# Splitting off a quarter of the weight subtractions to another engine, and merging two store semaphores, in a streaming encoder layer

## The chip, the cores and the metric

The kernel runs on one core of one Trainium2 chip. A core has TensorE (matrix products), VectorE and ScalarE (elementwise work), GpSimd (elementwise work and indirect transfers), SyncE, which here only issues transfers, and 16 DMA engines. The metric is the device time of one execution in microseconds; a median of several runs is given.

## The reference

One layer of a hybrid encoder works on 1024 frames, 16 meta tokens and 32 further frames. The parts that matter here, cut from the reference:

```python
u = x @ w_in                                  # q, k, v of branches A and B, gates
oa = window_attention_prompt(qa, ka, va, sinks)
ob = stick_breaking_prompt(qb, kb, vb)
mix = (sigmoid(ga) * (oa @ w_oa) + sigmoid(gb) * (ob @ w_ob)) @ w_out
h = layer_norm(ALPHA * x + mix, ln1_g, ln1_b)
# 32 experts in 4 groups, 2 experts for each row, blocks of 128 rows of one expert
yb = (silu(xblk @ w_gate[e]) * (xblk @ w_up[e])) @ w_down[e]
y = layer_norm(ALPHA * h + sum_of_two(yb, gates), ln2_g, ln2_b)
```

The outputs are y and the new rows of keys and values of both branches.

## The kernel before

Each operand of the large products is split into a rounded part `_hi` (fp32r, written by ScalarE) and the rest `_lo` (operand minus `_hi`, written by VectorE), and three products hi*hi, hi*lo and lo*hi are summed in PSUM. Each engine runs its own instruction list in order; the lists are tied by semaphores. There is no planner: the order on every engine is written out by hand.

The stages are: the combined projection, with branch A's attention woven in (stage A); branch B's stick-breaking attention (stage B); gates and mixing; the output projection with the first normalisation and the routing; the MoE loop; the collection of the results with the second normalisation.

**The border between stages A and B.** SyncE stores the tails of branch A's values and keys, `vat` and `kat` (80 KB each), early in stage A (lines 367 and 369, semaphore `a_stored`, 16 for each store). When the last projected chunk is in SBUF it stores all of branch B's keys and values, `kvb` (4224 KB, line 374), and fills the tail of the DRAM table `y_rows` with finite numbers (8192 KB, line 376); both count on `stored`. It waits for these two (line 379) before it loads cached rows over the chunks that they read. Stage B's staging writes over the SBUF chunks that held branch A's keys and values, so ScalarE (line 978) and VectorE (line 1335) wait for `vat` and `kat` ahead of it. Behind its wait ScalarE has the table load (line 980), `stage_kq(0)` and everything of stage B; VectorE has `stage_rest`; TensorE's first scores (line 632) wait for what both have staged (`b_lokq`). A further store onto `stored`, `tok_table`, comes much later, and GpSimd waits for all three (line 1689).

**The MoE loop.** The blocks are numbered b; an expert e has one block or more. Its weights are three thirds (gate and up for half the hidden width, the same for the other half, down), each 128x4096 in SBUF (`e_raw`, `e_hi`, `e_lo`), single-buffered. SyncE loads a third in two pieces when TensorE has used the third of the expert before. ScalarE rounds each third in four quarters of 128x1024 (`round_third`, line 1142, counts `e_hi`); VectorE subtracts in four quarters (`rest_third`, line 1574, counts `e_split`, 12 an expert). TensorE's `block_mm` waits for the quarter that it is about to use: lines 874 to 876 are the gate and up products of the two halves, lines 890 to 892 the down products.

In a new expert's block VectorE's list (`new_expert`, line 1599) is: third 0, third 1, `hidden(0)` (line 1582, writes `hid` from ScalarE's silu in SBUF and a product in PSUM), a quarter of third 2, `rest_h(0)` (line 1594, `hb_lo`), a quarter, `hidden(1)`, two quarters, `rest_h(1)`, `rest_x` (line 1588, `xb_lo` of the next block). TensorE transposes `hid` (line 858) ahead of the sixth step of half 1 and ahead of the second step of the down product. ScalarE's list is: third 0, the results of the block before, third 1, `silu(0)`, two quarters of third 2, `round_h(0)` (line 1157, `hb_hi`), two quarters, `silu(1)`, `round_x` (line 1152), `round_h(1)`. If an expert has further blocks, `more_blocks` runs the same without the weights. GpSimd fetches the rows of the next block (`fetch`: two one-element operations at line 1731, a copy of indices at line 1740, an indirect transfer at line 1744), each time behind TensorE's transposition of the block before (line 852).

Of the kernel before, what the change touches and what calls it, by code (L numbers as in the profile page):

```python
# [33 lines left out]
AWIN = 128  # L34
# [101 lines left out]
def build(nc, io):  # L136
    with ExitStack() as ctx:
# [210 lines left out]
        def _(sp):  # L348
# [13 lines left out]
            for k in range(2, NCH):  # L362
                sp.wait_ge(s("u_mm"), 3 * (k - 1))
                sp.dma_start(wraw[k % 2][:], io["w_u"][CHUNKS[k]]).then_inc(s(f"w_in{k % 2}"), 16)
                if k == FIRST + 1:
                    sp.wait_ge(s("u_out"), 3)
                    sp.dma_start(io["vat"], U[:, C_VA, SEQ - AWIN:MET]).then_inc(s("a_stored"), 16)
                    sp.wait_ge(s("rope_done"), 3)
                    sp.dma_start(io["kat"], U[:, C_KA, SEQ - AWIN:MET]).then_inc(s("a_stored"), 16)
                    sp.dma_start(ck_a[:], io["ck_a"]).then_inc(s("cache_in"), 16)  # L370
                    sp.dma_start(cv_a[:], io["cv_a"]).then_inc(s("cache_in"), 16)
# [6 lines left out]

            sp.wait_ge(s("stored"), 16 * 2)
            sp.wait_ge(s("cache_in"), 16 * 2)  # L380
# [58 lines left out]
            for t in range(NTL):  # L439
                M = rows_of(t)  # L440
                sp.wait_ge(s("out_done"), t + 1)
                sp.dma_start(io["y"][P * t:P * t + M, :], on[t % 2][0:M, :]).then_inc(s(f"y_out{t % 2}"), 16)
            sp.wait_ge(s("stored"), 16 * 3)
            sp.wait_ge(s("a_stored"), 16 * 2)
            sp.wait_ge(s("y_out0"), 16 * ((NTL + 1) // 2))
# [4 lines left out]
        def _(pe):  # L450
# [410 lines left out]
            def block_mm(b, e, first):  # L861
                for half in range(2):
                    if not first:
                        pe.wait_ge(s("hid"), 2 * (b - 1) + (half + 1))
                    for k in range(KD):
                        if half == 0 and k == 0:
                            pe.wait_ge(s("xb_split"), 2 * b + 2)
                        if half == 1 and k == 5:
                            turn_h(b, 0)
                        if k % 2 == 0:  # L870
                            q = k // 2
                            pe.wait_ge(s("e_split"), 12 * e + (4 * half + q + 1))
                        o, c = ps[:, half, :], slice(2 * HH * k, 2 * HH * k + 2 * HH)
                        pe.matmul(o, xb_hi[:, k, :], e_hi[half][:, c], start=k == 0, stop=False)  # L874
                        pe.matmul(o, xb_hi[:, k, :], e_lo[half][:, c], start=False, stop=False)  # L875
                        last = pe.matmul(o, xb_lo[:, k, :], e_hi[half][:, c], start=False, stop=k == KD - 1)  # L876
                        if k in (3, 7):
                            last.then_inc(s(f"w_used{half}"), 1)
# [3 lines left out]
                for k in range(4):  # L882
                    if k == 1:
                        turn_h(b, 1)
                    if k % 2 == 0:
                        pe.wait_ge(s("hb_split"), 2 * b + (k // 2 + 1))
                    pe.wait_ge(s("e_split"), 12 * e + (8 + k + 1))
                    for c in range(2):
# [17 lines left out]
        def _(act):  # L906
# [70 lines left out]
            act.wait_ge(s("a_out"), NUA + 1)  # L977
            act.wait_ge(s("a_stored"), 16 * 2)

# [66 lines left out]
            act.wait_ge(s("b_out"), NT * PAIRS)  # L1046
            act.wait_ge(s("stored"), 16 * 2)
            act.activation(oa_hi[:, :, 0:LIVE], U[:, C_QA:C_QA + 4, 0:LIVE], ACT.Copy).then_inc(s("oa_hi"), 1)
# [168 lines left out]
        def _(dve):  # L1217
# [116 lines left out]
            dve.wait_ge(s("a_out"), NUA + 1)  # L1334
            dve.wait_ge(s("a_stored"), 16 * 2)

# [232 lines left out]

            def rest_third(n, e, pieces=range(4)):  # L1570
                for q in pieces:
                    dve.wait_ge(s("e_hi"), 12 * e + (4 * n + q + 1))
                    c = slice(PIECE * q, PIECE * q + PIECE)
                    dve.tensor_tensor(e_lo[n][:, c], e_raw[n][:, c], as_f32(e_hi[n][:, c]), ALU.subtract  # L1574
                                      ).then_inc(s("e_split"), 1)
# [23 lines left out]
            def new_expert(b, e):  # L1599
# [4 lines left out]
                rest_h(0, b)  # L1604
                rest_third(2, e, range(1, 2))
                hidden(1, b, False)
                rest_third(2, e, range(2, 4))
                rest_h(1, b)
                rest_x(b + 1)

# [59 lines left out]
        def _(pool):  # L1670
# [17 lines left out]
            pool.wait_ge(s("pool_step"), 1)  # L1688
            pool.wait_ge(s("stored"), 16 * 3)

# [42 lines left out]
            def fetch(b, first):  # L1733

                if not first:
# [10 lines left out]
                                        ).then_inc(s("x_got"), 16)  # L1746

            def more_blocks(e, b):
                last = pool.value_load(last_blk[0:1, bass.ds(e, 1)], min_val=0, max_val=MAXBLK - 1)
# [4 lines left out]
            pool.wait_ge(s("tokens"), 2)  # L1754
            fetch(0, True)
            pool.wait_ge(s("plan"), 3)
            fetch(1, False)
            more_blocks(0, 0)
            with pool.Fori(1, NE) as e:
                b = pool.value_load(last_blk[0:1, bass.ds(e - 1, 1)], min_val=0, max_val=MAXBLK - 2) + 1  # L1760
                fetch(b + 1, False)
                more_blocks(e, b)
            nb = pool.value_load(last_blk[0:1, NE - 1:NE], min_val=NE - 1, max_val=MAXBLK - 1) + 1
# [111 lines left out]
```

## Time and profile before

| | |
|---|---|
| median of 3 runs | 1825.58 us (1820.71 to 1827.15) |
| profiled execution, its own time | 1827.15 us |
| its span, first to last instruction | 1825.4 us |
| mean granted TensorE clock | 0.943 |
| busy share TensorE, VectorE, ScalarE, GpSimd | 90%, 62%, 48%, 14% |
| stage B | about 312 to 520 us |
| MoE loop | about 996 to 1742 us |

A row of a timeline gives the start in microseconds from the span's start, the duration, the engine, the line of the kernel, the operation, what it writes and reads, and in brackets how long the engine had been idle before it and what released it. "x4" behind a row means that four neighbouring instructions were merged into it. SPq is SyncE's queue; the duration of its rows is that of issuing a transfer. A row of a table of stretches gives the stretch and its length, then the busy time (and number of instructions) of TensorE's products, TensorE's weight loads (PEld), VectorE, ScalarE and GpSimd, then the granted TensorE clock as a share of 2.4 GHz, the share of the DMA engines' time that was used, and GB/s.

### The profile page before, as it was taken

To read this page: it belongs to the slowest core of one execution; us is meant where nothing else is said; L and a number is where in the kernel's file an instruction comes from. 1 tells how busy PE (TensorE), PEld (TensorE's weight loads), DVE (VectorE), ACT (ScalarE), POOL (GpSimd) and SP (SyncE) were. 2 spreads that over 40 slices of the span, in tenths; PEclk is the share of its full clock that TensorE was granted. 3 is DMA by queue.
4 is the path that set the end of the run, shared out by engine and by line. 5 is a ranking of instruction groups with operands and counts; after the bars stand their busy time and mean duration, and the time that the engine had idled before them with its cause. 6 is when DMAs were issued, how large, how long until landed. Compare 5 with 4: busy or idle time off the path is not lost. (4 is left out here: it accounts for less than half of the span.)

```text
span 1825.4 us, 27916 instructions
## 1 busy us (share of the span) xinstructions
PE 1634.4 (90%) x9539; PEld 1374.9 (75%) x9540; DVE 1139.5 (62%) x1815; ACT 870.8 (48%) x1354; POOL 259.8 (14%) x282
## 2 busy tenths in 40 slices
PE   8999999988979999978992999999999999999900
PEld 8988888666669999976871778887777887777700
DVE  3466564788752222225888684468886666888856
ACT  3134444666641111113223584467885565878822
POOL 0000000000000000002553111112111111121156
PEclk9999999799889999999995999999999999999955
DMA  4101001600001111114215886769997587999853
GB/s 183 53 24 36 24 24 73 242 1 2 1 36 35 63 40 34 57 56 159 81 50 167 314 330 215 266 251 402 389 406 260 201 332 291 381 401 398 335 173 123
DMA packets 60303, 315.37 MB, mean 173 GB/s; under 512 B 7553, under 2 KB 8337, under 8 KB 35665
## 3 DMA queue, kind: packets, MB, share of 16 engines
q1 hardware_dynamic: 45536, 263.26, 38.0%
q0 software_dynamic: 8944, 30.31, 5.1%
q10 hardware_dynamic: 5760, 20.97, 2.8%
q8 instruction: 40, 0.66, 0.2%
q14 instruction: 23, 0.18, 0.0%
HBM read 271.86 MB, written 42.66 MB: 172 GB/s over the span
## 5 line engine op out<-in xcount | busy, mean ns | idle before, releaser
L1574 DVE TENSOR_TENSOR we_lo<-we_raw,we_hi 128x1024 fp32r<-128x1024 f32 x384 | 449.0, 1218 | 53.7 <-ACT we_hi L1142 53.7
L1142 ACT ACTIVATE we_hi<-we_raw 128x1024 fp32r<-128x1024 f32 x384 | 377.8, 1048 | 71.9 <-issue 42.2
L874 PE MATMUL ps<-we_hi,xb_hi 128*128 128x512 f32 x640 | 257.8, 403 | 5.8 <-DVE we_lo L1574 3.7
L876 PE MATMUL ps<-we_hi,xb_lo 128*128 128x512 f32 x640 | 251.6, 393 | 0.0
L875 PE MATMUL ps<-we_lo,xb_hi 128*128 128x512 f32 x640 | 251.2, 393 | 0.0
L456 PE MATMUL ps<-xT_hi,win_hi 128*128 128x358 f32 (+1 forms) x432 | 145.2, 336 | 8.3 <-DVE win_lo L1234 8.3
L874 PEld LDWEIGHTS ps<-we_hi,xb_hi 128*128 128x128 f32 x640 | 121.1, 189 | 41.1 <-DVE we_lo L1574 13.3
L457 PE MATMUL ps<-xT_lo,win_hi 128*128 128x358 f32 (+1 forms) x432 | 141.3, 327 | 0.0
L876 PEld LDWEIGHTS ps<-we_hi,xb_lo 128*128 128x128 f32 x640 | 121.0, 189 | 26.8
L458 PE MATMUL ps<-xT_hi,win_lo 128*128 128x358 f32 (+1 forms) x432 | 141.0, 326 | 0.0
L875 PEld LDWEIGHTS ps<-we_lo,xb_hi 128*128 128x128 f32 x640 | 121.3, 189 | 23.0
L890 PE MATMUL ps<-we_hi,hb_hi 128*128 128x512 f32 x320 | 136.2, 426 | 0.1
L772 PE MATMUL ps<-xT_hi,wmix_hi 128*128 128x352 f32 x384 | 126.6, 330 | 6.6 <-DVE wmix_lo L1395 6.6
L1731 POOL TENSOR_TENSOR tick<-const 1x1 f32<-1x1 f32 x82 | 43.8, 535 | 614.6 <-PE ps L852 578.4
L892 PE MATMUL ps<-we_hi,hb_lo 128*128 128x512 f32 x320 | 126.5, 395 | 0.0
L891 PE MATMUL ps<-we_lo,hb_hi 128*128 128x512 f32 x320 | 126.1, 394 | 0.0
L773 PE MATMUL ps<-xT_lo,wmix_hi 128*128 128x352 f32 x384 | 124.9, 325 | 0.0
L774 PE MATMUL ps<-xT_hi,wmix_lo 128*128 128x352 f32 x384 | 124.8, 325 | 0.0
L1582 DVE TENSOR_TENSOR hid<-sg,ps 128x256 f32<-128x256 f32 x80 | 33.4, 418 | 102.7 <-ACT sg L1146 102.7
L456 PEld LDWEIGHTS ps<-xT_hi,win_hi 128*128 128x128 f32 x432 | 81.7, 189 | 9.2 <-DVE win_lo L1234 8.0
L918 ACT ACTIVATE U<-ps 128x358 f32<-128x358 f32 (+1 forms) x54 | 25.3, 469 | 121.9 <-PE ps L458 121.5
L457 PEld LDWEIGHTS ps<-xT_lo,win_hi 128*128 128x128 f32 x432 | 81.8, 189 | 0.4
(308 smaller groups left out, 3217.4 us busy)
## 6 DMA issues: line engine op xcount, KB each, us to landing
we_raw<-w_moe SPq DMA_DIRECT2D x192, 1024.0 KB, 7.9
y_rows<-yb ACTq DMA_DIRECT2D x40, 512.0 KB, 7.9
wmix_raw<-w_mix SPq DMA_DIRECT2D x24, 512.0 KB, 3.4
win_raw<-w_u SPq DMA_DIRECT2D x18, 512.0 KB, 3.4
y_rows<-U SPq DMA_DIRECT2D x1, 8192.0 KB, 33.6
xT_raw<-xT SPq DMA_DIRECT2D x8, 536.0 KB, 8.3
kvb<-U SPq DMA_DIRECT2D x1, 4224.0 KB, 13.3
wout_raw<-w_out SPq DMA_DIRECT2D x8, 512.0 KB, 11.2
```

The source lines that it names most:

```text
L456: pe.matmul(o, whi[n][:, kk, :], xh[:, kk, a:b], start=kk == 0, stop=False)
L457: pe.matmul(o, whi[n][:, kk, :], xl[:, kk, a:b], start=False, stop=False)
L458: return pe.matmul(o, wlo[n][:, kk, :], xh[:, kk, a:b], start=False, stop=kk == KD - 1)
L772: pe.matmul(o, ghi[n][:, k, :], hi, start=first, stop=False)
L874: pe.matmul(o, xb_hi[:, k, :], e_hi[half][:, c], start=k == 0, stop=False)
L875: pe.matmul(o, xb_hi[:, k, :], e_lo[half][:, c], start=False, stop=False)
L876: last = pe.matmul(o, xb_lo[:, k, :], e_hi[half][:, c], start=False, stop=k == KD - 1)
L890: pe.matmul(o, hb_hi[:, k, :], e_hi[2][:, cols], start=k == 0, stop=False)
L891: pe.matmul(o, hb_hi[:, k, :], e_lo[2][:, cols], start=False, stop=False)
L892: last = pe.matmul(o, hb_lo[:, k, :], e_hi[2][:, cols], start=False, stop=k == 3)
L1142: act.activation(e_hi[n][:, c], e_raw[n][:, c], ACT.Copy).then_inc(s("e_hi"), 1)
L1574: dve.tensor_tensor(e_lo[n][:, c], e_raw[n][:, c], as_f32(e_hi[n][:, c]), ALU.subtract).then_inc(s("e_split"), 1)
```

## The change

Two things are done. First, of the four quarters of each third the fourth is taken from VectorE and given to GpSimd, three an expert, in a new function `rest_last`, which counts on a new semaphore `e_split3`; `e_split` now counts nine an expert, and TensorE waits for one or the other. In VectorE's list the quarters of third 2 stand differently, and `rest_x` goes ahead of `rest_h(1)`. Second, the semaphore `a_stored` is gone: `vat` and `kat` count on `stored`, and all waits on either are renumbered.

```diff
                     sp.wait_ge(s("u_out"), 3)
-                    sp.dma_start(io["vat"], U[:, C_VA, SEQ - AWIN:MET]).then_inc(s("a_stored"), 16)
+                    sp.dma_start(io["vat"], U[:, C_VA, SEQ - AWIN:MET]).then_inc(s("stored"), 16)
                     sp.wait_ge(s("rope_done"), 3)
-                    sp.dma_start(io["kat"], U[:, C_KA, SEQ - AWIN:MET]).then_inc(s("a_stored"), 16)
+                    sp.dma_start(io["kat"], U[:, C_KA, SEQ - AWIN:MET]).then_inc(s("stored"), 16)
...
-            sp.wait_ge(s("stored"), 16 * 2)
+            sp.wait_ge(s("stored"), 16 * 4)
...
-            sp.wait_ge(s("stored"), 16 * 3)
-            sp.wait_ge(s("a_stored"), 16 * 2)
+            sp.wait_ge(s("stored"), 16 * 5)
...
                             q = k // 2
-                            pe.wait_ge(s("e_split"), 12 * e + (4 * half + q + 1))
+                            if q < 3:
+                                pe.wait_ge(s("e_split"), 9 * e + (3 * half + q + 1))
+                            else:
+                                pe.wait_ge(s("e_split3"), 3 * e + (half + 1))
...
-                    pe.wait_ge(s("e_split"), 12 * e + (8 + k + 1))
+                    if k < 3:
+                        pe.wait_ge(s("e_split"), 9 * e + (6 + k + 1))
+                    else:
+                        pe.wait_ge(s("e_split3"), 3 * e + 3)
...
             act.wait_ge(s("a_out"), NUA + 1)
-            act.wait_ge(s("a_stored"), 16 * 2)
+            act.wait_ge(s("stored"), 16 * 4)
...
             act.wait_ge(s("b_out"), NT * PAIRS)
-            act.wait_ge(s("stored"), 16 * 2)
+            act.wait_ge(s("stored"), 16 * 4)
...
             dve.wait_ge(s("a_out"), NUA + 1)
-            dve.wait_ge(s("a_stored"), 16 * 2)
+            dve.wait_ge(s("stored"), 16 * 4)
...
-            def rest_third(n, e, pieces=range(4)):
+            def rest_third(n, e, pieces=range(3)):
...
                 rest_third(2, e, range(1))
                 rest_h(0, b)
-                rest_third(2, e, range(1, 2))
+                rest_third(2, e, range(1, 3))
                 hidden(1, b, False)
-                rest_third(2, e, range(2, 4))
+                rest_x(b + 1)
                 rest_h(1, b)
-                rest_x(b + 1)
...
-            pool.wait_ge(s("stored"), 16 * 3)
+            pool.wait_ge(s("stored"), 16 * 5)
...
+            def rest_last(n, e):
+
+                pool.wait_ge(s("e_hi"), 12 * e + (4 * n + 4))
+                c = slice(3 * PIECE, 4 * PIECE)
+                pool.tensor_tensor(e_lo[n][:, c], e_raw[n][:, c], as_f32(e_hi[n][:, c]), ALU.subtract
+                                   ).then_inc(s("e_split3"), 1)
+
...
             fetch(0, True)
+            for n in range(3):
+                rest_last(n, 0)
             pool.wait_ge(s("plan"), 3)
             fetch(1, False)
             more_blocks(0, 0)
             with pool.Fori(1, NE) as e:
                 b = pool.value_load(last_blk[0:1, bass.ds(e - 1, 1)], min_val=0, max_val=MAXBLK - 2) + 1
                 fetch(b + 1, False)
+                rest_last(0, e)
+                rest_last(1, e)
+                rest_last(2, e)
                 more_blocks(e, b)
```

## Rows read from the trace of the kernel before

**Rows 1.** The page's first part: busy time, share of the span, instructions.
```profile
PE 1634.4 (90%) x9539; PEld 1374.9 (75%) x9540; DVE 1139.5 (62%) x1815; ACT 870.8 (48%) x1354; POOL 259.8 (14%) x282
```

**Rows 2.** Timeline of SyncE's queue, 296 to 360 us.
```profile
312.08 0.65 SPq L376 DMA_DIRECT2D y_rows<-U  x1
345.75 0.33 SPq L382 DMA_DIRECT2D cv_b<-cv_b  x1
```

**Rows 3.** Timelines of ScalarE and of TensorE at the start of stage B.
```profile
312.15 1.28 ACT L980 ACT_TABLE_LOAD   x1 [0.81 <-DVE U L1317]
...
317.06 0.34 PE L632 MATMUL ps<-kh,qh 64*128 64x144 f32 x2 [2.88 <-DVE ql L1346]
```

**Rows 4.** Timeline of ScalarE over a block of the MoE loop.
```profile
1296.00 3.91 ACT L1142 ACTIVATE we_hi<-we_raw 128x1024 fp32r<-128x1024 f32 x4 [1.53 <-issue]
...
1301.43 3.91 ACT L1142 ACTIVATE we_hi<-we_raw 128x1024 fp32r<-128x1024 f32 x4 [0.56 <-ACT yb L1133]
...
1308.02 0.38 ACT L1157 ACTIVATE hb_hi<-ps 128x256 fp32r<-128x256 f32 x1 [0.51 <-PE ps L858]
1308.30 2.00 ACT L1142 ACTIVATE we_hi<-we_raw 128x1024 fp32r<-128x1024 f32 x2
...
1314.50 3.91 ACT L1142 ACTIVATE we_hi<-we_raw 128x1024 fp32r<-128x1024 f32 x4 [1.51 <-issue]
```

**Rows 5.** Timeline of TensorE over the same block and the next one's start.
```profile
1298.37 0.50 PE L874 MATMUL ps<-we_hi,xb_hi 128*128 128x512 f32 x1
...
1302.60 0.39 PE L874 MATMUL ps<-we_hi,xb_hi 128*128 128x512 f32 x1
...
1307.54 0.44 PE L858 MATMUL ps<-const,hid 128*128 128x128 f32 x2
...
1312.18 0.38 PE L858 MATMUL ps<-const,hid 128*128 128x128 f32 x2
...
1316.87 0.50 PE L874 MATMUL ps<-we_hi,xb_hi 128*128 128x512 f32 x1
```

**Rows 6.** Timeline of VectorE over the same block.
```profile
1297.09 4.63 DVE L1574 TENSOR_TENSOR we_lo<-we_raw,we_hi 128x1024 fp32r<-128x1024 f32 x4 [0.71 <-ACT we_hi L1142]
1302.53 4.63 DVE L1574 TENSOR_TENSOR we_lo<-we_raw,we_hi 128x1024 fp32r<-128x1024 f32 x4 [0.81 <-ACT we_hi L1142]
1307.08 0.41 DVE L1582 TENSOR_TENSOR hid<-sg,ps 128x256 f32<-128x256 f32 x1
...
1310.69 0.42 DVE L1582 TENSOR_TENSOR hid<-sg,ps 128x256 f32<-128x256 f32 x1 [0.60 <-ACT sg L1146]
1311.03 2.35 DVE L1574 TENSOR_TENSOR we_lo<-we_raw,we_hi 128x1024 fp32r<-128x1024 f32 x2
```

**Rows 7.** Table of stretches, at the start of stage B.
```profile
318.00:320.00 2.00, 2.00 (x14) 1.67 (x14) 1.40 (x4) 1.50 (x4) 0.00 (x0) 0.61 1.03 418
```

**Rows 8.** Timelines of GpSimd and VectorE, 846 to 850 us, in the stage before.
```profile
846.26 2.40 POOL L1702 TENSOR_TENSOR hkeep<-hkeep,g 128x1024 f32<-128x1024 f32 x1 [1.36 <-ACT hkeep L1099]
847.16 2.58 DVE L1438 TENSOR_TENSOR ms_lo<-mT,ms_hi 128x1024 fp32r<-128x1024 f32 x1 [3.27 <-ACT ms_hi L1084]
848.74 3.21 POOL L1719 TENSOR_TENSOR hkeep<-hkeep,b 128x1024 f32<-128x1024 f32 x1
```

**Rows 9.** Timeline of GpSimd in the same MoE block.
```profile
1311.17 1.12 POOL L1731 TENSOR_TENSOR tick<-const 1x1 f32<-1x1 f32 x1 [14.50 <-PE ps L852]
1312.24 1.18 POOL L1740 COPY idx<-tokens 128x1 int32 x1
```

**Rows 10.** TensorE behind two gaps (timeline), and a stretch behind each.
```profile
852.01 1.09 PE L792 MATMUL ps<-const,hkeep 128*128 128x128 f32 x8 [1.86 <-POOL hkeep L1719]
...
852.00:854.00 2.00, 1.99 (x13) 1.82 (x14) 0.00 (x0) 0.86 (x2) 0.00 (x0) 1.00 0.64 240
...
1023.95 0.50 PE L874 MATMUL ps<-we_hi,xb_hi 128*128 128x512 f32 x1 [3.73 <-DVE we_lo L1574]
...
1025.00:1026.00 1.00, 1.00 (x4) 0.81 (x3) 1.00 (x2) 1.00 (x2) 0.00 (x0) 0.50 0.95 385
```

## The prediction, made before the change was run

> **What bounds the kernel now.** I read the page first: TensorE is busy 90% of the span, so the question is where it idles or will be made to [rows 1]. The change touches two places. The first is the border between the two attention stages. The queue of SyncE issues two large stores there, `kvb` and the filling of `y_rows`; the filling goes out at 312.08 and the next transfer of that queue, which waits for both stores, only at 345.75, so both have landed at 345.7 and not before [rows 2]. Meanwhile ScalarE begins stage B at 312.15 with its table load, and TensorE has its first scores at 317.06 [rows 3]: today the two stores cost nothing, because stage B runs over them. The second place is the MoE loop. I took two consecutive blocks of one expert each, which repeat to 0.01 us: one begins at 1298.37 and the next at 1316.87, a period of 18.50 [rows 5]. The views of ScalarE and VectorE over the same stretch show the chain that starts a block: ScalarE rounds the first quarter of the new weights, VectorE subtracts it, TensorE begins 0.06 later [rows 4 to 6]. Behind that start TensorE is gapless but for about 0.2 at the transposition at 1307.54, which waits for `hid` behind eight subtractions on VectorE [rows 5, 6].
>
> **Part 1: the merged semaphore.** `vat` and `kat` now count on `stored`, and ScalarE and VectorE wait ahead of stage B for `stored` >= 64, not for `a_stored` >= 32. Sixty-four is all four stores: `vat`, `kat`, and also `kvb` and the filling. So ScalarE, in whose queue the table load and all of `stage_kq(0)` stand behind this wait, starts at 345.75 instead of 312.15: 345.75 - 312.15 = **33.6 us** [rows 2, 3]. VectorE's `stage_rest` stands behind the same wait, and TensorE needs both (`b_lokq`); what it can do alone, the small transpositions of values before 317.06, is over after some two microseconds. Nothing later absorbs it: loads of the next stage wait for stage B's own end. The other renumbered waits (the fourth of SyncE, the one ahead of the mixing, GpSimd's five) ask for what they asked for before, so they cost nothing.
>
> TensorE's clock: today it is granted full at the first scores and 0.61 over 318 to 320 [rows 7], as the level falls from 2.4 to 1.2 GHz after the 2.88 gap. A mean of 0.61 over those 2 us is full speed to 318.4 and half after it, so 1.4 us of scores ran at full. Behind 33.6 us of idle time they would run at the lower level from the start: at most 1.4 more. It could also rise sooner. I take +0.5, between -5 and +1.4.
>
> **Part 2: a quarter of the subtractions goes to GpSimd.** Each new expert has 12 subtractions of 128x1024. Nine stay on VectorE, at 1.22 for one and 1.14 apart in a row of them (4 in 4.63) [rows 6]; the last quarter of each third goes to GpSimd. What such an operation costs there, and what it does to its neighbour, one place of the trace shows. GpSimd multiplies 128x1024 in 2.40. VectorE's subtraction of just this kind, started 0.90 into it, lasts 2.58 and ends 1.08 behind GpSimd's end; GpSimd's next one, issued meanwhile, lasts 3.21 and ends 2.21 behind VectorE's [rows 8]. So the two never overlap: each waits for the other's end, then 2.21 on GpSimd or 1.08 on VectorE. The first to ask gets it: GpSimd's one-element operation started at 1311.17, 0.14 into a VectorE subtraction, ends at 1312.29, ahead of the second subtraction of that pair; its next operation, which starts after that second one, waits it out (1.18) [rows 6, 9].
>
> In the Trainium skill, SBUF — State Buffer, "SBUF: two separate sides", the port pair that the two engines share is described as an exclusive lock held for the whole instruction, for VectorE operations with two inputs in SBUF too. The rows show this with 2.58 for 1.22. By that rule the sum is the one below; if only the 2.40 of the operation counted and nothing were locked, it would be that of the rival "no lock".
>
> Now the block of 18.50, hand-laid with zero at TensorE's first matmul (1298.37). ScalarE's times keep their distances [rows 4].
> - Third 0: VectorE does three quarters to 2.21 (-1.28 + 1.22 + 2 x 1.14). The fourth is rounded at 1.54; GpSimd gets in at 2.21 and ends at 4.42. TensorE wants it at 4.23 (1302.60 [rows 5]): 0.2 of waiting and 0.1 of restart.
> - Third 1: rounded from 4.11 on; VectorE is let in at 4.42 and does 5.50, 6.63, 7.77. GpSimd asks at 7.05, gets in at 7.77, ends at 9.98. `hid` of half 0 has an input in PSUM, which I take as free of the lock; it ends at 8.1 instead of 9.12, so the 0.2 ahead of the transposition is won back. TensorE wants the last quarter at about 10.2: in time.
> - Third 2: VectorE's first quarter waits to 9.98, ends at 11.06; `hb_lo` to 11.4; second quarter 11.3 to 12.5. ScalarE has rounded the last quarter at about 12.1 (its pair starts 0.28 behind the start of `hb_hi`, 1308.30 against 1308.02, and takes 2.00). GpSimd asks at 12.2, VectorE's third quarter would start at 12.4. GpSimd is first: 12.5 to 14.7. VectorE's third quarter then ends at 15.8, and `hid` of half 1, queued behind it, at 16.1, where today it ends at 12.74 (1310.69 + 0.42) [rows 6].
> - TensorE wants that `hid` at 13.81 (1312.18 [rows 5]), with the shift of 0.1 at 13.9. It comes at 16.2: **2.3 of waiting and 0.1 to 0.2 of restart**. From there both of its followers run as before: TensorE 4.7 to the next block, and ScalarE `hb_hi`, 1.51 of issue, the first quarter, VectorE 1.22, also 4.7 [rows 4 to 6]. `rest_x` ahead of `rest_h` costs nothing: `hb_lo` then ends at 17.7, and TensorE wants it at 18.0.
>
> Period 16.2 + 4.7 = 20.9 to 21.0 against 18.50: **+2.45 a block**. Blocks that follow a second block of an expert start earlier against TensorE; laid the same way their GpSimd request is 0.3 ahead of VectorE's third quarter and the stall is as long. The loop runs over experts 1 to 31, each with one such block: 31 x 2.45 = **76 us**. `fetch` on GpSimd slips behind the last subtraction by about 1 to 2 us and has more than 4 of slack in a longer period: nothing. For expert 0 the three subtractions on GpSimd hold up the quarters that stand ahead of `rest_x(0)`: about +1, and `fetch(1)` behind them up to +1; I take +1.5.
>
> The waits of TensorE on `e_split3` are as many as before; nothing. Clock in the stalls: behind a gap of 1.86 the grant stayed at 1.00, one of 3.73 was followed by 0.50 [rows 10]. The stall's idle time is 2.1, nearer the first; I take no fall. If each were followed by a stretch at half as long as the gap of 3.73 was (some 3.6 us), it would add 1.8 a block, 31 x 1.8 = 56. For the race in third 2 the bounds are 2.45 and, if VectorE goes first, 0.1 to 0.2 a block.
>
> **Sum.** The profiled execution took 1827.15 (span 1825.4), 1.6 above the median of 1825.58. 1827.15 + 33.6 + 0.5 + 76 + 1.5 = 1938.8; against the median 1937.2. I say **1938** (+6.2%), own range 1926 to 1950.
>
> **Rivals.**
> - VectorE goes first in third 2. My margin is only 0.2 us, and both sides are sums of six durations. Then `hid` comes at 13.9, GpSimd's turn hides behind it, and a block costs +0.1 to +0.2, 31 of them 3 to 6: 1827 + 34 + 6 = 1867. Where some blocks fall one way and some the other, the time lies between 1867 and 1938.
> - No lock between these two forms. Then the fourth quarters come in time and only the 0.2 at the first transposition is won: 31 x 0.2 = 6. 1827 + 34 - 6 = 1855. Against it stand 2.58 and 3.21 for 1.22 and 2.40 [rows 8].
> - The clock falls in every stall: 1938 + 56 = 1994. For it, one gap of 2.88 in a thinly loaded stage was followed by a fall [rows 3, 7]; against it, 1.86 in a dense stage was not [rows 10].
> - The other side, not slower: the relief of VectorE pays for the border. It would have to give back 33.6 - 9.1 = 24.5 us, 0.8 for each of 31 blocks, from the point where a block takes 17.7. The start of a block hangs on ScalarE and one subtraction (4.7 behind `hb_hi`'s transposition), which the change leaves alone, so 0.2 is to be had; with 0.8 and no lock it would be about 1836 at best.
> - The change doesn't delay stage B: only if the stores landed before 312, which the transfer that waits for them to 345.75 excludes [rows 2]; under 0.01.
>
> **How the numbers follow.** Forecast 0.60; VectorE first, or mixed, 0.20; clock 0.09; no lock 0.07; something between or beyond, mostly a stall of another length, 0.03; not slower 0.01. The time is that of the likeliest. The range of 8 in 10 runs from 1852, which takes in the first two rivals, to 1962, the own range with a fall of the clock in a fifth of the stalls; outside are the 0.09 of the clock and the ends of the others. All cases but the last carry the 33.6, so slower has 0.98. A difference of under 0.5% (9 us) is about what a measurement of this kernel can't tell from none.
>
> **What would show it.** ScalarE's table load should stand at about 345.8, released by the DMA of `y_rows`, and the first scores at about 350.7. In the MoE loop VectorE's `we_lo` should number 288 and GpSimd's 96, with GpSimd at 2.4 to 3.5 each and some of VectorE's lengthened to over 2; the period of single blocks 20.9; the wait of TensorE on `hid` at half 1 some 2.1 us, 31 times. I am wrong if the table load stays at 312, if neither engine's subtractions lengthen, or if the third quarter of third 2 starts ahead of GpSimd's.

## The result, and the profile after

The changed kernel takes 1924.11 us in the median of four runs (1923.86 to 1931.53); the kernel before, on the same chip, 1826.37 (1820.71 to 1827.28). The ratio is 1.0551, with a 95% interval of 1.0526 to 1.0575: slower by some 98 us. The profiled execution took 1927.98 us (span 1926.2), 100.8 more than that of before. The forecast was 1938. The kernel before alone spreads from 1813.26 to 1830.13 us over 29 runs, with a mean granted clock of 0.951 in the shortest and 0.941 in the longest, so a difference of a few microseconds between two medians is not read here.

The page's first part of the kernel after, to be read beside [rows 1]:

```profile
PE 1651.0 (86%) x9539; PEld 1390.4 (72%) x9540; DVE 1144.0 (59%) x1719; ACT 872.0 (45%) x1354; POOL 502.0 (26%) x378
```

VectorE has 96 instructions fewer and is not less busy (1144.0 against 1139.5 us); GpSimd has 96 more, and 242 us more. That is the first sign that the work was not relieved but stretched. The groups of `we_lo` on both engines (count, busy time and mean ns of one, then what ended the idle time) say it outright, first the one group of before, all on VectorE, then the two of after:

```profile
L1574 DVE TENSOR_TENSOR we_lo<-we_raw,we_hi 128x1024 fp32r<-128x1024 f32 x384 | 449.0, 1218 | 53.7 <-ACT we_hi L1142 53.7
```

```profile
L1579 DVE TENSOR_TENSOR we_lo<-we_raw,we_hi 128x1024 fp32r<-128x1024 f32 x288 | 450.0, 1607 | 121.8 <-ACT we_hi L1147 111.9 <-issue 8.6
L1756 POOL TENSOR_TENSOR we_lo<-we_raw,we_hi 128x1024 fp32r<-128x1024 f32 x96 | 277.3, 2889 | 292.7 <-ACT we_hi L1147 292.6
```

The border between the stages, from the timelines of SyncE's queue, ScalarE and TensorE after (compare [rows 2, 3]):

```profile
313.35 0.65 SPq L376 DMA_DIRECT2D y_rows<-U  x1
...
345.58 1.28 ACT L985 ACT_TABLE_LOAD   x1 [32.97 <-DMA y_rows<-U]
...
350.49 0.49 PE L631 MATMUL ps<-kh,qh 64*128 64x144 f32 x2 [35.03 <-DVE ql L1351]
```

The table load waits 33 us for the filling of `y_rows`, and the first scores come 33.43 us later than before. Not all of that is the border: SyncE issued the filling 1.27 us later than before (313.35 against 312.08), since stage A ended later in this profile. The wait itself is 32.97 where it was 0.81, so 32.2. The granted clock then, in the table of stretches after, and for comparison a stretch of before:

```profile
350.00:352.00 2.00, 1.51 (x10) 1.27 (x10) 0.43 (x1) 0.84 (x1) 0.00 (x0) 0.50 0.19 39
...
358.00:360.00 2.00, 2.00 (x16) 1.22 (x16) 1.97 (x3) 1.27 (x3) 0.00 (x0) 0.75 0.00 0
360.00:362.00 2.00, 1.74 (x18) 1.29 (x20) 2.00 (x4) 1.13 (x4) 0.00 (x0) 1.00 0.00 0
```

```profile
338.00:340.00 2.00, 2.00 (x17) 1.43 (x18) 1.20 (x3) 1.78 (x3) 0.00 (x0) 0.77 1.01 406
```

TensorE runs at the lower level (1.2 GHz) for the first 8.5 us of stage B; before, the same code had 1.4 us at full and then about 20 at half. From its first scores to ScalarE's first operation behind stage B (521.46 before, 551.55 after) the stage had 44.1 us at the lower level and took 201.1 us, before 49.4 and 204.4. So the kernel is 33.4 us late at the first scores and 30.3 at `hid` of the first MoE block.

In the MoE loop I follow one mark through all 40 blocks, `hid` of half 1 on VectorE. From block 1 to block 39 it takes 762.5 us, 694.2 before: +68.3, and +1.7 from block 0 to 1. So 33.4 - 3.1 + 1.7 + 68.3 and 0.5 behind it make the 100.8. Now the stall that I had forecast, in the list of waits (total us, number, longest us; 22 of the 31 blocks that begin an expert inside the loop have it) and on TensorE's timeline over four blocks:

```profile
PE ps L857 <- DVE hid L1587: 48.0, 22, 2.2
```

```profile
1688.30 0.44 PE L857 MATMUL ps<-const,hid 128*128 128x128 f32 x2 [2.16 <-DVE hid L1587]
...
1693.04 0.50 PE L876 MATMUL ps<-we_hi,xb_hi 128*128 128x512 f32 x1
...
1697.58 0.50 PE L876 MATMUL ps<-we_hi,xb_hi 128*128 128x512 f32 x1 [0.16 <-POOL we_lo L1756]
...
1702.50 0.38 PE L857 MATMUL ps<-const,hid 128*128 128x128 f32 x2
...
1709.40 0.44 PE L857 MATMUL ps<-const,hid 128*128 128x128 f32 x2 [2.17 <-DVE hid L1587]
...
1715.40 0.39 PE L876 MATMUL ps<-we_hi,xb_hi 128*128 128x512 f32 x1
...
1724.26 0.38 PE L857 MATMUL ps<-const,hid 128*128 128x128 f32 x2
...
1728.85 0.38 PE L857 MATMUL ps<-const,hid 128*128 128x128 f32 x2
...
1733.54 0.50 PE L876 MATMUL ps<-we_hi,xb_hi 128*128 128x512 f32 x1
...
1742.98 0.38 PE L857 MATMUL ps<-const,hid 128*128 128x128 f32 x2
...
1749.89 0.44 PE L857 MATMUL ps<-const,hid 128*128 128x128 f32 x2 [2.19 <-DVE hid L1587]
...
1754.64 0.50 PE L876 MATMUL ps<-we_hi,xb_hi 128*128 128x512 f32 x1
```

L857 is the transposition of `hid`; L876 at 1693.04, 1715.40, 1733.54 and 1754.64 is the first product of a block; at 1697.58 it is the one that waits for third 0's last quarter. The transposition at 1728.85 waits for nothing. The three blocks that begin at 1693.04, 1715.40 and 1733.54 last 22.36, 18.14 and 21.10 us, against 18.50 each before [rows 5]; blocks that follow one another as single blocks of an expert repeat this cycle of three. Two things make it. The first is in the table of stretches: the gap that ends at 1709.40 is followed by a fall of the granted clock, and the gap of the same length that ends at 1749.89 isn't.

```profile
1708.00:1710.00 2.00, 0.60 (x4) 0.56 (x5) 2.00 (x4) 0.12 (x1) 1.38 (x3) 1.00 0.68 283
1710.00:1712.00 2.00, 2.00 (x8) 1.55 (x7) 0.88 (x2) 0.48 (x2) 0.99 (x1) 0.67 0.14 45
1712.00:1714.00 2.00, 2.00 (x7) 1.51 (x6) 1.13 (x1) 2.00 (x3) 0.00 (x0) 0.50 0.80 289
...
1750.00:1752.00 2.00, 2.00 (x10) 1.58 (x11) 1.37 (x3) 0.38 (x1) 1.02 (x2) 1.00 0.50 209
```

Behind 12 of the 22 stalls TensorE runs at 1.2 GHz for 3.4 us, which puts 1.26 us more between the stall and the next block's start (6.00 against 4.74). The second thing is who gets in first in third 2. VectorE, GpSimd and ScalarE, in the block with a stall and in the one after it:

```profile
1700.80 0.41 DVE L1587 TENSOR_TENSOR hid<-sg,ps 128x256 f32<-128x256 f32 x1
...
1704.49 4.53 DVE L1579 TENSOR_TENSOR we_lo<-we_raw,we_hi 128x1024 fp32r<-128x1024 f32 x2
1708.94 0.41 DVE L1587 TENSOR_TENSOR hid<-sg,ps 128x256 f32<-128x256 f32 x1
...
1721.91 0.41 DVE L1587 TENSOR_TENSOR hid<-sg,ps 128x256 f32<-128x256 f32 x1
...
1725.59 2.34 DVE L1579 TENSOR_TENSOR we_lo<-we_raw,we_hi 128x1024 fp32r<-128x1024 f32 x2
1727.86 0.40 DVE L1587 TENSOR_TENSOR hid<-sg,ps 128x256 f32<-128x256 f32 x1
```

```profile
1700.08 3.06 POOL L1756 TENSOR_TENSOR we_lo<-we_raw,we_hi 128x1024 fp32r<-128x1024 f32 x1 [2.56 <-ACT we_hi L1147]
1705.27 2.66 POOL L1756 TENSOR_TENSOR we_lo<-we_raw,we_hi 128x1024 fp32r<-128x1024 f32 x1 [2.13 <-ACT we_hi L1147]
...
1727.04 3.17 POOL L1756 TENSOR_TENSOR we_lo<-we_raw,we_hi 128x1024 fp32r<-128x1024 f32 x1 [2.79 <-ACT we_hi L1147]
```

```profile
1703.20 2.00 ACT L1147 ACTIVATE we_hi<-we_raw 128x1024 fp32r<-128x1024 f32 x2
...
1724.96 2.00 ACT L1147 ACTIVATE we_hi<-we_raw 128x1024 fp32r<-128x1024 f32 x2
```

Count from `hid` of half 0 (1700.80 and 1721.91). VectorE's pair starts at +3.69 and +3.68, so its third quarter wants to start at +4.83 both times (1.14 later). ScalarE's last pair of roundings stands behind `hb_hi`, and that behind TensorE's transposition: it starts at +2.40 in the first block and at +3.05 in the second, where TensorE is late from the fall. GpSimd therefore asks at +4.47 in the first, gets in ahead of the third quarter, and the pair lasts 4.53 us instead of 2.34; in the second it asks at +5.13, comes too late, waits itself (3.17), and `hid` is there in time. In the Trainium skill, SBUF — State Buffer, "Who interferes with whom", this is the sentence that issue order and not the shape of the operation decides who blocks; these rows agree, with 0.36 us to the one side and 0.30 to the other. All 31 blocks go by it: counted in the same way, GpSimd asks 0.33 to 0.39 us ahead of the third quarter in the 22 blocks with the stall, and 0.28 to 0.46 us behind its start in the nine without.

That a fall is what makes the next block free of the stall was first only a pattern: of the 12 falls eight were followed by a block of a new expert, and all eight had no stall; three fell before a second block of an expert, one in the last. The ninth block without a stall is block 1, the loop's first; it begins behind 5.36 us of idle TensorE, and its first 2.8 us run at the lower level. The last two experiments test the pattern.

### The profile page after: what moved, and what is told of

Its sections match the earlier page's. It is cut to its first block, busy times and chain, and to the rows that moved or that the text cites. A ratio compares the mean times of both kernels' runs of the same rounds, so it can differ in the third digit from the quotient of the medians.

```text
span 1926.2 us, 27915 instructions
## 1 busy us (share of the span) xinstructions
PE 1651.0 (86%) x9539; PEld 1390.4 (72%) x9540; DVE 1144.0 (59%) x1719; ACT 872.0 (45%) x1354; POOL 502.0 (26%) x378
## 4 chain that ended last, share of the span: by engine, by line
PE 38%; DVE 10%; issue 10%; ACT 9%; POOL 3%; DMA 2%; ACTq 2%; DVEq 0%; SPq 0%; POOLq 0%
ACT we_hi L1147 6%; DVE we_lo L1579 5%; PE ps L771 5%; PE ps L772 5%; PE ps L773 5%; PE ps L876 4%; PE ps L878 3%; PE ps L877 3%; PE ps L895 2%; PE ps L897 2%; PE ps L896 2%; ACT yb L1138 1%; PE ps L827 1%; PE ps L829 1%; PE ps L828 1%
## 5 line engine op out<-in xcount | busy, mean ns | idle before, releaser
L1579 DVE TENSOR_TENSOR we_lo<-we_raw,we_hi 128x1024 fp32r<-128x1024 f32 x288 | 450.0, 1607 | 121.8 <-ACT we_hi L1147 111.9
L1756 POOL TENSOR_TENSOR we_lo<-we_raw,we_hi 128x1024 fp32r<-128x1024 f32 x96 | 277.3, 2889 | 292.7 <-ACT we_hi L1147 292.6
L876 PE MATMUL ps<-we_hi,xb_hi 128*128 128x512 f32 x640 | 259.2, 405 | 11.9 <-DVE we_lo L1579 5.5
L876 PEld LDWEIGHTS ps<-we_hi,xb_hi 128*128 128x128 f32 x640 | 121.0, 189 | 51.0 <-DVE we_lo L1579 13.5
L895 PE MATMUL ps<-we_hi,hb_hi 128*128 128x512 f32 x320 | 140.8, 440 | 0.0
L897 PE MATMUL ps<-we_hi,hb_lo 128*128 128x512 f32 x320 | 134.0, 419 | 0.0
L896 PE MATMUL ps<-we_lo,hb_hi 128*128 128x512 f32 x320 | 133.5, 417 | 0.0
L1162 ACT ACTIVATE hb_hi<-ps 128x256 fp32r<-128x256 f32 x80 | 30.8, 385 | 130.7 <-PE ps L857 130.7
## 6 DMA issues: line engine op xcount, KB each, us to landing
y_rows<-U SPq DMA_DIRECT2D x1, 8192.0 KB, 32.2
```

The costliest lines, as they stand in the source:

```text
L895: pe.matmul(o, hb_hi[:, k, :], e_hi[2][:, cols], start=k == 0, stop=False)
L897: last = pe.matmul(o, hb_lo[:, k, :], e_hi[2][:, cols], start=False, stop=k == 3)
L1756: pool.tensor_tensor(e_lo[n][:, c], e_raw[n][:, c], as_f32(e_hi[n][:, c]), ALU.subtract).then_inc(s("e_split3"), 1)
```

## The experiments

The first eight kernels stand against runs of before with a median of 1819.6 us (four kernels) and 1819.0 (four), the last two against 1826.05.

### One part alone

**merge_only**: the kernel before with the merged semaphore and its renumbered waits, nothing in the MoE loop.

> The kernel before with the merged semaphore alone. Theory (the border costs the landing of the two large stores, and the two parts of the change add up): ScalarE's table load at 345.6, net cost at the end of the stage 29 to 33 us, so 1855 to 1860 us. Rival (the parts interact, and the border costs little without the new load on GpSimd): within 5 us of the kernel before.

1852.49 us, ratio 1.0168 (1.0123 to 1.0213): +32.9 between the medians, though only +25.9 between the two profiled executions, because stage B took 197.1 us in this one (33.3 of them at the lower level) and 204.4 in that of before. The net cost is at the upper end of the 29 to 33 us that I had expected. Its timeline of ScalarE shows the same wait, and the MoE loop has its 18.50 again:

```profile
345.15 1.28 ACT L979 ACT_TABLE_LOAD   x1 [33.00 <-DMA y_rows<-U]
```

**split_only**: the changed kernel with `a_stored` kept as it was.

> The changed kernel with a_stored kept as before, so only the work moved to GpSimd. Theory (two engines exclude each other on these subtractions, and GpSimd wins the race in third 2 in about 22 of 31 blocks): 1826 + 71 = 1897 us, between 1890 and 1902, with the same 22 stalls on hid of about 2.2 us. Rival (the parts interact): far from 1826 + 71, below 1880 or above 1910.

1888.52 us, ratio 1.0373 (1.0321 to 1.0424): +68.9, with the same blocks of 21.1, 21.6 and 18.9 us from `hid` to `hid`. That is a little under the 1890 to 1902 that I had expected from a kernel before of 1826; here it stood at 1819.6. 32.9 + 68.9 = 101.8, against some 98 for both: within their intervals the two parts add up. The table load waits as little as before, and starts 1.28 us later, as the issue of the filling did in the changed kernel:

```profile
313.43 1.28 ACT L986 ACT_TABLE_LOAD   x1 [0.81 <-DVE U L1323]
```

**three_stores**: merge_only, but the filling of `y_rows` counts on a semaphore of its own, for which only those wait who waited for it before. Stage B waits for three stores. The cut is shown against merge_only.

```diff
-   U[:, C_KB:C_KB + 1, 0:D].to_broadcast([P, MAXBLK - NE, D])).then_inc(s("stored"), 16)
+   U[:, C_KB:C_KB + 1, 0:D].to_broadcast([P, MAXBLK - NE, D])).then_inc(s("filled"), 16)
...
-            act.wait_ge(s("stored"), 16 * 4)
+            act.wait_ge(s("stored"), 16 * 3)
```

> The merged semaphore alone, but the filling of y_rows counts on a semaphore of its own, so the border waits for vat, kat and kvb and no more for the 8 MB. Theory (the price is the landing of the last store waited for): kvb lands 12.4 to 13.3 us behind its issue, so 12 to 13 us at the border, 1828 to 1836. Rival (a wait behind any large store costs the queue's whole traffic): 1850 or more, as merge_only.

1831.81 us, ratio 1.0057 (1.0033 to 1.0081): +12.8. The table load now waits for the other store:

```profile
324.35 1.28 ACT L981 ACT_TABLE_LOAD   x1 [12.52 <-DMA kvb<-U]
```

So of the 33 us some 12.5 are `kvb`'s and the rest the filling's; the wait lasts until the last store that the number covers.

**order_only**: the kernel before with nothing but VectorE's new order.

```diff
                 rest_h(0, b)
-                rest_third(2, e, range(1, 2))
+                rest_third(2, e, range(1, 3))
                 hidden(1, b, False)
-                rest_third(2, e, range(2, 4))
-                rest_h(1, b)
+                rest_third(2, e, range(3, 4))
                 rest_x(b + 1)
+                rest_h(1, b)
```

> The kernel before with VectorE's new order alone (third quarter of third 2 ahead of hidden(1), rest_x ahead of rest_h(1)), all twelve subtractions on VectorE. Theory: hid comes 0.5 later, inside 1.1 of slack, but hb_lo then ends at about 16.0 in the block where TensorE wants it at 15.5, so some 0.4 to 0.5 a single block: +9 to +15 us, 1829 to 1835. Rival (the order costs nothing, as my prediction said): within 4 us of the kernel before.

1822.88 us in ten runs, ratio 1.0006 (0.9984 to 1.0028): not to be told from no change. My expectation of +9 to +15 us fell. The wait that I had expected is there,

```profile
1314.50 0.49 PE L890 MATMUL ps<-we_hi,hb_hi 128*128 128x512 f32 x1 [0.38 <-DVE hb_lo L1594]
```

but the blocks still repeat at 18.50: the 0.38 us is taken from the idle time ahead of the next block, which starts when ScalarE and VectorE have its first quarter, not when TensorE is ready.

### The race in third 2

**split_hid_first**: split_only with `hidden(1)` ahead of the third quarter.

```diff
-                rest_third(2, e, range(1, 3))
+                rest_third(2, e, range(1, 2))
                 hidden(1, b, False)
+                rest_third(2, e, range(2, 3))
                 rest_x(b + 1)
```

> split_only with hidden(1) moved ahead of the third quarter of third 2 in VectorE's list, GpSimd's work unchanged. Theory (the loss is that hid stands behind a subtraction that is locked out): hid comes at 12.9 in the block and no more stalls TensorE; the third quarter ends at 15.8 against 15.5 wanted, so at most 0.3 to 0.7 a block is left: 1835 to 1850 us, though GpSimd's three operations last as long as before. Rival (the loss is that GpSimd's quarters come late, whatever VectorE's order): 1890 to 1900 us.

1877.45 us, ratio 1.0275 (1.023 to 1.0319). The wait for `hid` is gone, but the gain that I had expected is not there. The result lies between the 1835 to 1850 that I had expected and the 1890 to 1900 of the rival, so neither was right. The list of waits names what took its place, 31 times, and VectorE's timeline shows why:

```profile
PE ps L896 <- DVE hb_lo L1600: 51.1, 31, 2.1
```

```profile
1664.24 2.82 DVE L1580 TENSOR_TENSOR we_lo<-we_raw,we_hi 128x1024 fp32r<-128x1024 f32 x1
1666.98 1.28 DVE L1594 TENSOR_TENSOR xb_lo<-ps,xb_hi 128x512 fp32r<-128x512 f32 x2
1668.17 0.41 DVE L1600 TENSOR_TENSOR hb_lo<-ps,hb_hi 128x256 fp32r<-128x256 f32 x1
```

The third quarter is still blocked by GpSimd (2.82 for 1.22 us), and `hb_lo`, now behind it and behind `xb_lo`, is late in place of `hid`. Single blocks repeat at 19.68 us, where three of the cycle in split_only take 61.6, 20.5 each. GpSimd still goes first, and VectorE's new order mostly changed which of its results came late.

**split_gps_waits**: split_only, where GpSimd's subtraction of third 2 waits until `hid` of half 1 is written, so that VectorE is first in every block.

```diff
+                pool.wait_ge(s("hid"), 2 * b + 2)
                 rest_last(2, e)
```

> split_only with GpSimd's last subtraction of a block made to wait for hid of half 1 first, so VectorE goes first in every block. Theory (the race): the wait on hid is gone, GpSimd's operation runs from about 14 to 16.2 in the block and TensorE wants it at 17: a block of 18.6 to 19.2, so 1832 to 1848 us. Rival (GpSimd's quarters are simply late for TensorE): the later start makes it worse, 1900 us or more.

1839.54 us in ten runs, ratio 1.0087 (1.0062 to 1.0111). No wait for `hid` is left on TensorE's products, and single blocks repeat at 18.92, as `hid` of half 1 and GpSimd's subtraction behind it show:

```profile
1719.89 0.41 DVE L1588 TENSOR_TENSOR hid<-sg,ps 128x256 f32<-128x256 f32 x1
...
1738.81 0.41 DVE L1588 TENSOR_TENSOR hid<-sg,ps 128x256 f32<-128x256 f32 x1
```

```profile
1739.37 2.40 POOL L1757 TENSOR_TENSOR we_lo<-we_raw,we_hi 128x1024 fp32r<-128x1024 f32 x1 [4.17 <-DVE hid L1588]
```

One wait more on GpSimd takes back 0.029 of the 0.037, though GpSimd's result comes later for it. So most of the loss is who goes first in third 2; what is left is 0.4 us a block (0.16 of it TensorE's wait for GpSimd's quarter of third 0) and the first block.

**dummy_gps**: the kernel before with three subtractions of 128x1024 more an expert on GpSimd, each as early as `rest_last` would be. They write rows that nobody reads, nobody waits for them, and the outputs don't change. (The cut leaves out that each waits for the one before it.)

```diff
+                pool.wait_ge(s("e_hi"), 12 * e + (4 * n + 4))
+                pool.tensor_tensor(b1[:], hkeep[:, 0, :], g2[:], ALU.subtract).then_inc(s("extra"), 1)
```

> The kernel before, VectorE doing all twelve subtractions, with three further 128x1024 operations an expert on GpSimd, released by the same e_hi counts, on rows that nothing reads any more (into b1, so the outputs don't change) and that nobody waits for. Theory (the two engines exclude each other): 12 x 1.14 + 3 x 2.2 = 20.3 us of port a block already exceed 18.5, so 2 to 4 us a block and 1880 to 1945 us, with VectorE's subtractions lengthened to over 2 us three times a block. Rival (the loss of the change is the lateness of GpSimd's results, not a lock): within 5 us of the kernel before.

1965.83 us, ratio 1.0804 (1.0759 to 1.085): +147, more than expected. VectorE's subtractions, as many as before and the same, take 1681 ns each for 1218:

```profile
L1574 DVE TENSOR_TENSOR we_lo<-we_raw,we_hi 128x1024 fp32r<-128x1024 f32 x384 | 625.5, 1681 | 16.7 <-ACT we_hi L1142 16.7
```

Work that nobody wants, on an engine that is 14% busy, costs 8%. The rows that GpSimd fetches are not late: TensorE waits for them once, for 8.2 us, as before. In all that these traces show, what is left for the two engines to share is the way into SBUF.

**one_quarter**: the kernel before, where GpSimd takes the last quarter of third 1 only, the one place in which my working had found cover.

> The kernel before (a_stored kept, VectorE's old order), GpSimd takes the last quarter of third 1 alone. Theory: there GpSimd's 2.2 us fall where VectorE has only PSUM work or time to spare, hid of half 0 comes early and the 0.2 that TensorE loses ahead of its transposition is won: 31 x 0.2 = 6 us, ratio 0.996 to 0.998. Rival (any subtraction on GpSimd costs more than it frees): 2 us or more slower.

1818.22 us in twelve runs, ratio 0.999 (0.997 to 1.0009): not to be told from no change. In its trace TensorE's wait at the first transposition is gone and single blocks repeat at 18.44 for 18.50. Blocks behind a second block win nothing (18.00 for 17.96), and from block 1 to block 39 it is 693.4 us for 694.2: less than the 6 us that I expected and below what the runs can show.

### Why nine blocks have no stall

**fill_stall**: split_only with four products into a bank of PSUM that nobody reads at that time.

```diff
                     if k == 1:
+                        for _ in range(4):
+                            pe.matmul(ps[:, 7, :], hb_hi[:, 0, :], e_hi[2][:, 0:512], start=True, stop=True)
                         turn_h(b, 1)
```

> split_only with four products of 128x512 more a block on TensorE (into a bank of PSUM that nobody reads in this stage), right ahead of the transposition that waits for hid of half 1; results unchanged. They take some 0.9 us of the 2.17 us of idle time there, so about 1.25 is left. In the changed kernel the granted clock fell behind 12 of its 22 stalls, for 3.4 us each, and in all eight cases in which the next block was one of a new expert, that block had no stall. Theory (a fall makes TensorE late, so that ScalarE's last rounding and with it GpSimd's request come later, and VectorE is let in first): with the falls gone, every new expert's block stalls; single blocks repeat at 21.1 us each instead of 21.1, 21.6 and 18.9; some 30 waits for hid; the time rises by 8 x (21.1 - 18.9) = 18 less what the falls cost (12 x 1.3 = 16), and by up to 0.9 in each of the eight second blocks: 1888 to 1902. Rival (the blocks without a stall have another cause, and a fall only costs): the falls vanish, still some 22 waits, 1888 - 16 + 7 = 1873 to 1880. If the falls stay, nothing is told apart: 1888 to 1900.

1908.76 us, ratio 1.0471 (1.0424 to 1.0518). From 1026 us to the end of the loop the clock stays full, and now 30 blocks wait for `hid`; the pattern of three is gone, single blocks repeat at 21.11 to 21.16.

```profile
1752.85 0.44 PE L858 MATMUL ps<-const,hid 128*128 128x128 f32 x2 [1.26 <-DVE hid L1590]
...
1773.96 0.44 PE L858 MATMUL ps<-const,hid 128*128 128x128 f32 x2 [1.22 <-DVE hid L1590]
```

So the rival, that a fall only costs, is out: without falls the kernel is slower. The intervals of this ratio and of split_only's meet at 1.0424, so the loop itself decides: block 1 to block 39 takes 780.9 us, 20.3 more than in split_only (760.6). Eight blocks behind a second block take 22.46 for 21.51, which is the added work (7.6 in all); the rest comes mostly from what the cycle had saved, 63.4 against 61.6 us for three blocks. My 1888 to 1902 was a little low.

**late_start**: split_only with six such products ahead of the last step of the down product, so that TensorE begins each block late while the clock stays full.

```diff
+                        for _ in range(6):
+                            pe.matmul(ps[:, 7, :], hb_hi[:, 3, :], e_hi[2][:, 3 * D:3 * D + 512], start=True, stop=True)
```

> split_only with six products of 128x512 more a block on TensorE (into a bank that nobody reads in this stage), ahead of the last step of the down product, so that TensorE begins the next block some 1.4 us late against ScalarE's and VectorE's chain, with no fall of the clock; results unchanged. Theory (a late TensorE lets VectorE in first): hardly any wait for hid is left and TensorE is the bound at about 18.3 + 1.4 = 19.7 us a block against a mean of 20.5 for single blocks; 23 single blocks give back 0.8 each, the pairs stay near 39: about 1870, faster than the 1888 of split_only although TensorE has 40 x 1.4 = 56 us more to do. Rival (the order of the turns does not hang on when TensorE starts): the waits stay, shortened by the 1.4 at the most, and the time is 1888 or above.

1858.74 us, ratio 1.0188 (1.0152 to 1.0224): TensorE has some 55 us more to do (40 blocks x 6 x 0.23) and the kernel is faster than split_only, by half of its loss. Not one wait for `hid` is left; single blocks repeat at 19.2 (I had expected 19.7, and about 1870 in all). GpSimd asks and VectorE's pair starts at

```profile
1702.79 3.34 POOL L1759 TENSOR_TENSOR we_lo<-we_raw,we_hi 128x1024 fp32r<-128x1024 f32 x1 [2.62 <-ACT we_hi L1150]
```

```profile
1701.51 2.35 DVE L1582 TENSOR_TENSOR we_lo<-we_raw,we_hi 128x1024 fp32r<-128x1024 f32 x2
```

so the third quarter starts at 1702.65 (1701.51 + 1.14), 0.14 us ahead of GpSimd's request. The order of the turns hangs on when TensorE starts; it is the same in all 31 blocks, by 0.08 us at the least.

Of all these kernels none beats the kernel before.

## Why the prediction came close, and where its steps missed

- **The border**, 33.6 forecast: the wait is as described, and it took 32.2 us more than before. That the first scores came 33.43 late, so near to 33.6, owes 1.27 to stage A, which ended later in this profile; split_only, with the old semaphore, has the same 1.28. The merge alone measured 32.9 between medians.
- **The clock of stage B**, +0.5 forecast, with -5 as the one end: it became -3.1, of which 3.3 lie in stage B (201.1 us for 204.4) and -0.2 behind it. These traces don't show it to be an effect of the change. In split_only stage B runs the same code from the same place as before and took 192.7 us with 22.0 at the lower level, where before took 204.4 with 49.4; so the bounds of -5 and +1.4 were narrower than what this term does from one execution to the next.
- **The first expert**, +1.5 forecast: +1.7.
- **The lock**, and its price: right. GpSimd 2889 ns each, within the 2.4 to 3.5 that I had named, VectorE 1607 with some over 2 us, and dummy_gps shows that GpSimd's operation delays VectorE's with no dependence between them. That `hid`, with an input in PSUM, is free of it held too: at 1700.80 it takes 0.41 us while GpSimd's operation of 1700.08 to 1703.14 is under way, and VectorE's subtraction behind it takes 2.97.
- **The stall**, 2.3 us of waiting in third 2 and +2.45 a block: right where it occurs. TensorE waits 2.16 to 2.19, and a block with a stall and no fall takes 21.10, +2.60. Of these, 2.26 lie between the two transpositions of `hid` (6.91 for 4.64), 0.3 ahead of the first (1733.54 to 1742.98, 9.44 for 9.17), where TensorE waits 0.16 for third 0's last quarter; I had 0.1 there, since I thought the wait won back at that transposition.
- **31 such blocks**: wrong, there are 22. I had named the margin of the race (0.2 us; it was 0.36) and its mixed case as a rival, but worked out one block and took it for all. TensorE's start against the chain of the other two engines isn't the same in each block, and the race is decided by it: 0.36 us to the one side, 0.30 to the other.
- **No fall of the clock in a stall**: wrong in 12 of 22. I took the gap of 1.86 as the pattern [rows 10]; gaps of 2.17 were followed by a fall in some blocks and by none in others. A fall costs 1.26 us in its own block, where I had bounded it at 1.8, and by making TensorE late it removes the next block's stall.
- The two misses nearly cancel. 31 x 2.45 = 76 was forecast, 68.3 came: 22 stalls at 2.6 (57), 11 falls inside the stretch measured at 1.3 to 1.5 (15), eight blocks behind a fall that take 0.36 less than before (-3), and the eight pairs, where a second block wins 0.1 back, -1. Against the profiled execution the sum of 1938.8 is 10.8 too high: 7 from the loop and what follows it (77.5 forecast, 70.5 came), 3.6 from the clock of stage B and 0.2 from the border. That the loop's term is so near owes something to chance, and so does the sum.
- **`rest_x` ahead of `rest_h`** at no cost, and GpSimd's slack for `fetch`: held. order_only measured nothing, though TensorE does wait 0.38 us for `hb_lo` in it.
- **The renumbered waits** that ask for the same as before: no trace shows a wait that they lengthened.

Of the rivals, "no lock" is out by dummy_gps and "the relief of VectorE pays" by split_only; "VectorE first" is what split_gps_waits made of the kernel.

Not settled: why one gap of 2.17 us is followed by a fall and the next, of the same length, isn't. In the cycle of three it is each time the second of two stalled blocks in a row, but blocks 2 and 4 fell at their first stall, and so did block 38 of split_only; of the stalls that come behind a second block some were followed by a fall and some weren't.

## What to carry to other kernels

Before work goes from a busy engine to an idle one, ask what the two share: here the way into SBUF was taken in turns, so each moved operation was paid for by both, and operations that nobody wanted cost time as well. Where two engines take turns, lay out who asks first for every kind of block and not only for one, in a range of starts as wide as the clock and the neighbours can shift it; a margin of a few tenths of a microsecond can turn from one block to the next, and one wait more on the engine that has time can fix the order. A semaphore that counts several transfers waits for the slowest of them: merge two only where every waiter needs all that they cover.

## What I had not expected of the hardware

- A slowdown can pay. At 2.17 us of idle time the granted clock sometimes fell to its lower level for 3.4 us; with the falls filled out, the kernel became slower (1.0471 against 1.0373), and with TensorE made late by useless products it became faster (1.0188).
- Under the lock the two engines stretch each other even where neither waits for a result of the other: in dummy_gps VectorE's subtractions went from 1218 to 1681 ns each for three operations of GpSimd an expert, and the loss was 147 us, for 96 operations of 2588 ns (248 us, waits included) that nothing depends on.
- The clock of stage B is not a property of the code. The half-speed stretch at its start lasted about 20 us before, 8.5 after, 18 in merge_only and 9.4 in split_only, and the whole stage took between 192.7 us (22.0 of them at the lower level, split_only) and 204.4 us (49.4, before).
